# Low products of the one-hot matrices on GpSimd, and 23 instead of 26 u tiles among the quads

**Trace summary.** One profiled execution on the slowest core, in us unless ns is written; L12 is line 12 of the kernel. 1 busy time (PEld: TensorE's weight loads), 2 busy tenths in 40 slices (PEclk: granted clock), 3 DMA queues, 4 the chain that ended last, 5 costly groups with the idle time before them and its releaser, 6 DMA issues.

```text
span 3891.9 us, 57381 instructions
## 1 busy us (share of the span) xinstructions
PE 3771.2 (97%) x21920; PEld 3290.5 (85%) x21920; DVE 2111.6 (54%) x3552; ACT 1399.0 (36%) x2131; POOL 1978.0 (51%) x1520
## 2 busy tenths in 40 slices
PE   8999999999999999999999978999999987999998
PEld 7888778888888887788877767889999987999998
DVE  3212555220322056432124855439899968999997
ACT  4222253222322133432232433334477722333332
POOL 4444424444444442444443322546644465888885
PEclk9999999999999999999999988999999998999999
DMA  3222212222222221222223210234456699888885
GB/s 140 97 97 100 77 64 98 97 97 97 95 94 94 104 88 58 92 92 97 98 103 76 44 36 24 99 108 157 154 206 209 226 381 357 326 319 324 323 319 189
DMA packets 160292, 570.02 MB, mean 146 GB/s; under 512 B 19456, under 2 KB 85248, under 8 KB 105344
## 3 DMA queue, kind: packets, MB, share of 16 engines
q1 hardware_dynamic: 49392, 351.29, 25.7%
q10 hardware_dynamic: 96912, 115.76, 8.7%
q0 software_dynamic: 13824, 100.67, 6.3%
HBM read 510.93 MB, written 56.66 MB: 146 GB/s over the span
## 4 chain that ended last, share of the span: by engine, by line
issue 34%; POOL 26%; PE 24%; DVE 13%; ACT 1%; ACTq 1%; DMA 0%; POOLq 0%; DVEq 0%
POOL w_lo L563 25%; PE bank L1362 7%; PE bank L1364 7%; PE bank L1363 7%; DVE g_buf L3043 3%; DVE hot_parts L3025 2%; DVE hot_first L3026 1%; DVE hot_parts L3031 1%; DVE bank L3126 1%; DVE late_factor L3122 1%; DVE fetched L3116 1%; POOL fetched L657 1%; ACT w_hi L730 1%; DVE gk L2601 0%; PE bank L1904 0%
## 5 line engine op out<-in xcount | busy, mean ns | idle before, releaser
L563 POOL TENSOR_TENSOR w_lo<-raw,w_hi 128x512 fp32r<-128x512 f32 x1324 | 1807.6, 1396 | 1722.4 <-ACT w_hi L730 1695.0
L1362 PE MATMUL bank<-h_hi,w_hi 128*128 128x512 f32 (+1 forms) x3232 | 1235.9, 382 | 35.8 <-POOL w_lo L563 22.9
L1363 PE MATMUL bank<-h_lo,w_hi 128*128 128x512 f32 (+1 forms) x3232 | 1222.1, 378 | 0.0
L1364 PE MATMUL bank<-h_hi,w_lo 128*128 128x512 f32 (+1 forms) x3232 | 1222.1, 378 | 0.0
L730 ACT ACTIVATE w_hi<-raw 128x2048 fp32r<-128x2048 f32 x331 | 632.7, 1911 | 832.0 <-PE bank L1364 765.4
L1362 PEld LDWEIGHTS bank<-h_hi,w_hi 128*128 128x128 f32 x3232 | 609.9, 189 | 132.5 <-POOL w_lo L563 34.1
L1363 PEld LDWEIGHTS bank<-h_lo,w_hi 128*128 128x128 f32 x3232 | 610.1, 189 | 89.7 <-issue 3.4
L1364 PEld LDWEIGHTS bank<-h_hi,w_lo 128*128 128x128 f32 x3232 | 609.4, 189 | 88.8
L1362 PE MATMUL bank<-w_mix_hi,w_hi 128*128 128x416 f32 x1024 | 363.3, 355 | 16.0 <-DVE w_mix_lo L3071 15.0
L1364 PE MATMUL bank<-w_mix_hi,w_lo 128*128 128x416 f32 x1024 | 361.8, 353 | 0.0
L1363 PE MATMUL bank<-w_mix_lo,w_hi 128*128 128x416 f32 x1024 | 358.9, 350 | 0.0
(11 more groups left out here) (430 smaller groups left out, 4416.4 us busy)
## 6 DMA issues: line engine op xcount, KB each, us to landing
raw<-weights SPq DMA_DIRECT2D x331, 1024.0 KB, 4.8
s_store<-stage ACTq DMA_DIRECT2D x64, 416.0 KB, 4.7
g_store<-g_buf ACTq DMA_DIRECT2D x8, 3328.0 KB, 15.4
g_in<-g_store ACTq DMA_DIRECT2D x32, 832.0 KB, 6.7
s_in<-s_store ACTq DMA_DIRECT2D x32, 832.0 KB, 8.2
x<-x_in SPq DMA_DIRECT2D x4, 512.0 KB, 8.5
out<-x SPq DMA_DIRECT2D x8, 256.0 KB, 2.2
q_mask<-rows ACTq DMA_DIRECT2D x6, 256.0 KB, 4.3
```

Source lines behind the costliest of these rows:

```text
L563: pool.tensor_tensor(w_lo[:, slot, cols], raw[:, slot, cols], w_hi[:, slot, cols].bitcast(F32), ALU.subtract).then_inc(lo_written, 1)
L1362: pe.matmul(out_ap, w_hi[:, slot, cols], m_hi, start=start, stop=False)
L1363: pe.matmul(out_ap, w_hi[:, slot, cols], m_lo, start=False, stop=False)
L1364: return pe.matmul(out_ap, w_lo[:, slot, cols], m_hi, start=False, stop=stop)
```

**Old kernel.**

- time, median of three runs: 3894.67 us (3893.44 to 3897.62)
- profiled execution, its own time: 3893.74 us
- profiled execution, span: 3891.9 us
- busy over the span: PE, DVE, ACT, POOL: 3771.2, 2111.6, 1399.0, 1978.0 us
- quads, from first one-hot to last reduction: 2813.4 to 3112 us
- busy of 50 us at 2950 to 3000: PE, DVE, ACT, POOL: 49.30, 50.00, 38.94, 21.83 us
- busy of 50 us at 3200 to 3250: PE, DVE, ACT, POOL: 42.23, 47.68, 13.09, 34.63 us

**Task.**

```python
def _peer(h, w_q, sub_keys, u_tab, v_tab):
    ...
    best, pos = lax.top_k(cand, PEER_TOPK)
    idx = jnp.take_along_axis(cand_idx, pos, axis=-1)
    gate = jax.nn.softmax(best, axis=-1)
    def block_fn(args):
        tb, ib, gb = args
        u = u_tab[ib]
        act = jax.nn.gelu(jnp.einsum("td,thkd->thk", tb, u).astype(jnp.float32), approximate=False)
        vv = v_tab[ib]
        return jnp.einsum("thk,thkd->td", (gb * act).astype(vv.dtype), vv)
    ...
```

**Change tried.** VectorE no longer makes low products. For three quads of four GpSimd makes them, in between the four low pieces of the next u tile, and ScalarE waits for them before it scales; the fourth quad's stays on ScalarE. The quads are spread over 23 u tiles, by quarter tile, and 17 tiles follow them; the late steps are stretched over those 17.

```diff
-GATE_TILES = QUADS // 4
+GATE_TILES = 23
...
+        def quads_of(part, parts=4 * GATE_TILES):
+            return range(QUADS * part // parts, QUADS * (part + 1) // parts)
+        def by_pool(q):
+            return q % QUAD_BUFS < QUAD_BUFS - 1
+        def lows_through(q):
+            return q + 1 - (q + 1) // QUAD_BUFS
...
         @block.gpsimd
+            def hot_low(q):
+                if q >= QUADS or not by_pool(q):
+                    return
+                pool.wait_ge(sem("hot_written"), q + 1)
+                parts = hot_parts[q % QUAD_BUFS]
+                c_hl.up(pool.tensor_tensor(
+                    parts[:, :, P:2 * P], parts[:, :, 0:P].bitcast(F32),
+                    gate_lo[:, FETCHED + 4 * q:FETCHED + 4 * q + 4, None].to_broadcast([P, 4, P]), ALU.mult))
...
-            low_parts(early, (window - early) // 2)
-            for tile in range(window - (window - early) % 2, window + 1):
+            low_parts(early, (gating - early) // 2)
+            for tile in range(gating - (gating - early) % 2, gating + 1):
                 low_tile(tile)
+            for q in range(QUAD_BUFS):
+                hot_low(q)
+            for tile in range(gating + 1, window + 1):
+                pool.wait_ge(hi_written, tile + 1)
+                for part in range(PIECES):
+                    low_piece(tile % 2, part)
+                    for q in quads_of(PIECES * (tile - gating - 1) + part):
+                        hot_low(q + QUAD_BUFS)
...
-                while s < LATE_STEPS and 2.2 + 0.7 * (s - 3) <= tile - window:
+                while s < LATE_STEPS and 2.2 + 0.7 * (s - 3) <= (tile - window) * 14 / (AHEAD_TILES - WINDOW_AT):
...
         @block.scalar
-                    act.wait_ge(sem("hot_written"), q + 1)
+                    if by_pool(q):
+                        act.wait_ge(sem("hot_low_written"), since("hot_low_written") + lows_through(q))
+                    else:
+                        act.wait_ge(sem("hot_written"), q + 1)
...
                 for row in range(2 * GATE_TILES):
                     n = CHOICE_TILES * TT + row // 2
-                    for q in (2 * row, 2 * row + 1):
+                    for q in quads_of(row, 2 * GATE_TILES):
                         scale_hot(q + QUAD_BUFS)
                     stage_row(n, row % 2)
                     if row % 2:
                         store_tile(n)
...
-                    while s < LATE_STEPS and 3 + 1.4 * s <= row:
+                    while s < LATE_STEPS and 3 + 1.4 * s <= row * 14 / (AHEAD_TILES - WINDOW_AT):
...
         @block.tensor
                 for row in range(2 * GATE_TILES):
-                    quad(2 * row)
-                    quad(2 * row + 1)
                     for part in range(2):
+                        for q in quads_of(2 * row + part):
+                            quad(q)
                         ahead_row(CHOICE_TILES * TT + row // 2, row % 2, part)
...
         @block.vector
-                    local.up(dve.tensor_tensor(parts[:, :, 0:P], every, over_keys(chosen[:, 0]), ALU.is_equal))
-                    ins = dve.tensor_tensor(first[:, :, :], every, over_keys(chosen[:, 1]), ALU.is_equal)
-                    if q % QUAD_BUFS == QUAD_BUFS - 1:
-                        c_hot.up(ins)
-                        return
-                    local.held()
-                    c_hot.up(dve.tensor_tensor(parts[:, :, P:2 * P], parts[:, :, 0:P].bitcast(F32), over_keys(banks[5]),
-                                               ALU.mult))
+                    local.up(dve.tensor_tensor(first[:, :, :], every, over_keys(chosen[:, 1]), ALU.is_equal))
+                    c_hot.up(dve.tensor_tensor(parts[:, :, 0:P], every, over_keys(chosen[:, 0]), ALU.is_equal))
...
-                for row in range(2 * GATE_TILES):
-                    for q in (2 * row, 2 * row + 1):
-                        keep_quad(q)
-                    for q in (2 * row, 2 * row + 1):
-                        hots(q + QUAD_BUFS)
+                for q in range(QUADS):
+                    keep_quad(q)
+                    hots(q + QUAD_BUFS)
```

More of the change, by code:

```diff
@@ L160, in build @@
                       "slots_scored": ("z_read", 8), "slots_gelu": ("v_new_written", 8), "fetched_added": ("x_written2", 6),
-                      "slots_landed": ("late_landed", 64 + 32), "gate_args_written": ("decay_args", 6),
+                      "hot_low_written": ("decay_applied", 16), "slots_landed": ("late_landed", 64 + 32), "gate_args_written": ("decay_args", 6),
                       "selected": ("o_written", 8), "chosen_written": ("y2_written", 8),
@@ L557, in _, with low_piece @@
         def _(pool):
+            def low_piece(slot, q):
+                cols = slice(q * PIECE, (q + 1) * PIECE)
+                pool.tensor_tensor(w_lo[:, slot, cols], raw[:, slot, cols], w_hi[:, slot, cols].bitcast(F32),
+                                   ALU.subtract).then_inc(lo_written, 1)
             def low_part(slot):
                 for q in range(PIECES):
-                    cols = slice(q * PIECE, (q + 1) * PIECE)
-                    pool.tensor_tensor(w_lo[:, slot, cols], raw[:, slot, cols], w_hi[:, slot, cols].bitcast(F32),
-                                       ALU.subtract).then_inc(lo_written, 1)
+                    low_piece(slot, q)
             def low_parts(first, trips):
@@ L677, in _ @@
             window = TABLE_AT + WINDOW_AT
-            low_parts(early, (window - early) // 2)
-            for tile in range(window - (window - early) % 2, window + 1):
-                low_tile(tile)
+            gating = TABLE_AT + CHOICE_TILES * TT
+            c_hl = Count(pool, sem("hot_low_written"), since("hot_low_written"))
+            def hot_low(q):
[8 more added lines that the diff above has]
+            for tile in range(gating - (gating - early) % 2, gating + 1):
+                low_tile(tile)
+            for q in range(QUAD_BUFS):
[6 more added lines that the diff above has]
+                        hot_low(q + QUAD_BUFS)
             pool.wait_ge(sem("slots_landed"), since("slots_landed") + 16 * (2 * P // PAIRED + 2 * P // LATE))
@@ L1227, in experts @@
                         store_tile(n)
-                    if 2 * (row + 1) >= CHUNK // 4 * (stored_chunks + 1):
+                    if quads_of(row, 2 * GATE_TILES).stop >= CHUNK // 4 * (stored_chunks + 1):
                         c = stored_chunks
```

**Forecast.** VectorE bound the quads before (296 us); after the change a GpSimd-ScalarE chain of waits would, adding 15 us, and three u tiles behind the quads 11 us: +26 us, 3919 us, range 3872 to 3938 us.

**After the run.** The kernel now needs 0.88% more time.

The changed kernel takes 3930.64 us (median of four runs, 3924.99 to 3933.92) against 3895.23 us of the kernel before on the same chip: the ratio is 1.0088, 95% interval 1.0075 to 1.0100, slower by about 35 us. The forecast was 3919 us, slower, with a range to 3938 us.

A forecast was written before the change was run, and what follows sets the result against it.

The forecast's parts named there:

- the ring: Stage of the quads: GpSimd and ScalarE wait on each other, 13.5 us a turn, 23 turns 310 us, 15 us more.
- The three tiles: Behind the quads: three more u tiles must pass, each adding about 3.6 us to a step, together 11 us.
- The way to the other side: Quads: low products run ahead of ScalarE, VectorE's 249 us hold, time about 3859 us; chance of faster 0.22.

**Why the prediction was right, and which terms were off.**

**The main cause.** The change took the low products from VectorE, which set the pace of the quads, and put them into a ring between GpSimd and ScalarE that is longer. ScalarE splits the next u tile; GpSimd needs the split for its four low pieces, between which it now makes the low products; ScalarE needs those before it scales, and it scales before it stages the present tile and makes the next split. One turn, from split to split, takes 13.5 us on the mean of 23, where VectorE's pace was 11.36 us a tile over 26. Scaling three quads ahead instead of four, with the same work on every engine, opened the ring: the stage, to the first late fetch, fell from 317.0 to 283.5 us and the kernel from 3930.64 to 3891.54 us.

The three tiles that moved behind the quads have two sides. With them moved and the low products left on VectorE the kernel took 3913.90 us, 19 us more than before: the part behind the quads grew from 182.5 to 204.3 us, and VectorE's stage hardly shrank. With the low products on GpSimd and all 26 tiles kept it took 3962.19 us, 67 us more. Both together cost only 35 us, because in the ring each tile is a turn: three tiles fewer took the stage from 368.5 to 317.0 us, which is more than they cost behind it.

**The ring: the mechanism right, its sum partly by luck.** The prediction summed a turn to 13.5 us, and 15 us more for the quads; measured were 13.5 us a turn, 17 us more to the last reduction and 13 us more to the first late fetch. But terms of the sum were off and cancelled. It had GpSimd's four pieces and 3.4 low products in full, 9.3 us, and one scaling with what follows it on ScalarE, 2.1 us. By the shares of the chain of waits, GpSimd has about 6.3 us of a turn and ScalarE, beside the split, about 4.3 us (estimates: 47.2% and 32.1% of 13.46 us). A low product on GpSimd took 1.04 us and not the 1.26 us of a subtraction of the same size, and ScalarE has more to do at the end of a turn than one scaling, the low product of every fourth quad included: in the turn from 2977.35 us its last wait for GpSimd ended at 2983.9 us, 4.4 us before GpSimd's round did, and 7.4 us of its own work followed. With 26 tiles and GpSimd's low products the ring was bare to see, 13.3 us in most turns.

**The three tiles: the size was off.** They were put at 11 us, 3.6 us each, the difference between a late step (GpSimd's fetch of rows that VectorE scores and adds) with a tile and one without. The part behind the quads grew by 20.5 us. Two of the tiles fell among the steps and cost about that price, 7.8 us together. The third went behind the last step, where 9.6 us were added, close to the 9.0 us of TensorE's 48 matmuls at 0.187 us; for it the price of a step did not hold. The other 3.1 us lie ahead of the third step, where no tile was added, and their cause stays open. This term makes up most of the 12 us by which the time lies above the forecast of 3919 us.

**Why a step with a tile is longer.** The timelines of the kernel before, first VectorE, then GpSimd, show that a VectorE instruction on 128x2 elements takes 3.73 us in a step with a tile and 0.16 us in one without:

```profile
3203.41 3.73 DVE L3122 TENSOR_TENSOR late_factor<-late_gelu,late_gate 128x2 f32<-128x2 f32 x1 [0.27 <-ACT late_gelu L1290]
...
3212.33 0.16 DVE L3122 TENSOR_TENSOR late_factor<-late_gelu,late_gate 128x2 f32<-128x2 f32 x1 [0.27 <-ACT late_gelu L1290]
```

```profile
3202.09 5.03 POOL L563 TENSOR_TENSOR w_lo<-raw,w_hi 128x512 fp32r<-128x512 f32 x4
```

VectorE's 3.73 us begin in the second of GpSimd's four low pieces and end at 3207.14, the pieces at 3207.12. Those 3.6 us are the whole difference between the two steps. The Trainium skill (SBUF — State Buffer, section "SBUF: two separate sides") says that GpSimd and a VectorE instruction with two inputs in SBUF share a port pair, held exclusively, so that the other blocks. The trace agrees, except that here the wait lasted to the end of GpSimd's four pieces and not of the one that was running. VectorE's one-hot comparisons, which take one input from PSUM, stayed at 0.68 us beside GpSimd's low products.

**The way to the other side: wrongly priced.** The prediction's rival was that the low products run ahead of ScalarE, so that VectorE's 249 us for the quads hold and the three tiles give back 11 us, for about 3859 us. With the ring opened to three quads of lead the kernel stopped at 3891.54 us, the time of before within the noise. Two prices of the rival were too low: TensorE's own work in the stage is 11.1 us for a tile with 104/23 quads, 256 us over 23 tiles, and the three tiles then give back 20 us, not 11 us. With these the same sum gives about 3876 us (an estimate: 3895 - 39 + 20). The 15 us from there to 3891.54 us were not tried by themselves; in that run ScalarE still waited 36.2 us for GpSimd's low products. Before the change TensorE needed 10.9 us of each turn of 11.36 us, so VectorE, busy all of the time, stood only 0.5 us a turn in its way. TensorE's busy time does not tell this: it was 98.9% in two stretches of 100 us before and 91.2% with 23 tiles and the low products on VectorE, where TensorE's work by starts is 96% and about 85% (256 of 300 us). The weight loads' busy time (PEld) told it better, 97.0% and 86.5%; the two stretches of before:

```profile
sum 200.00, PE 197.74 PEld 194.08 DVE 200.00 ACT 152.82 POOL 90.77; mean PE 98.87 PEld 97.04 DVE 100.00 ACT 76.41 POOL 45.39
```

The Trainium skill (Trainium Kernel Development and Optimization, section "Performance Expectations") calls matmul busy time a bad measure of how close a kernel is to its bound, and weight-load busy time a good one; these two traces agree.

**What to carry to other kernels.**

Before work moves from the busiest engine to an idle one, follow who waits for the new work and what that one must do before it feeds the idle engine again: if the chain closes on itself, its turn is a sum of service times and can set the pace, however idle each engine is (GpSimd was busy 63 of 100 us), and every item that goes round it costs a turn. Look also at how far the second-busiest engine is from full, by the starts of its instructions, as that bounds the gain. A ring can be opened without moving any work, by consuming one item later; one quad less of lead was worth 39 us here, and two were worth less than one.

**What was not expected of the hardware.**

GpSimd's multiplication with an operand broadcast along 128 elements took 1.04 us for 128x512, its subtraction of two full operands of that size 1.26 us. An instruction of VectorE on 128x2 elements waited 3.6 us for GpSimd, to the end of the last of its four instructions back to back. And a store of a u tile on ScalarE's queue took 3.0 to 3.4 us to issue 6.2 us after the 3.3 MB store of the gate buffer, and 0.34 us when that lay 12.8 us back.
